# Which of an expert's 64 rows its tokens take: ranks dealt with a step of eight

**Profiler page.** One profiled execution on the slowest core, in us unless ns is written; L12 is line 12 of the kernel. 1 busy time (PEld: TensorE's weight loads), 2 busy tenths in 40 slices (PEclk: granted clock), 3 DMA queues, 4 the chain that ended last, 5 costly groups with the idle time before them and its releaser, 6 DMA issues. The chain is left out here.

```text
span 1871.8 us, 29986 instructions
## 1 busy us (share of the span) xinstructions
PE 1724.1 (92%) x12438; PEld 1155.0 (62%) x12438; DVE 959.9 (51%) x1633; ACT 514.3 (27%) x974; POOL 397.9 (21%) x403
## 2 busy tenths in 40 slices
PE   7999988889899999999999999899999789898887
PEld 3554478777788888788888888654443223233332
DVE  2675875556478888923488889543141010011014
ACT  4222643441354545300311111540131101101101
POOL 0000007610388887500010111200000000000000
PEclk9999998999999999999999999999999898898999
DMA  9453034204332222232485422502869999999996
GB/s 360 179 193 147 12 90 105 56 7 171 145 135 90 91 86 75 104 109 78 154 325 206 119 90 91 185 29 106 345 242 390 423 425 426 426 426 427 424 425 285
DMA packets 81579, 383.82 MB, mean 205 GB/s; under 512 B 34330, under 2 KB 37402, under 8 KB 55456
## 3 DMA queue, kind: packets, MB, share of 16 engines
q1 hardware_dynamic: 71328, 354.23, 49.1%
q0 software_dynamic: 6816, 26.25, 3.8%
q10 hardware_dynamic: 3296, 1.38, 0.3%
HBM read 363.57 MB, written 23.59 MB: 207 GB/s over the span
## 5 line engine op out<-in xcount | busy, mean ns | idle before, releaser
L4056 PE MATMUL psum<-mem 128*64 128x512 f32 x1504 | 352.3, 625 | 7.6 <-ACT mem L4112 2.5
L2102 PE MATMUL psum<-mem 128*128 128x256 f32 x1232 | 267.5, 379 | 4.6 <-ACT mem L380 3.5
L2102 PEld LDWEIGHTS psum<-mem 128*128 128x128 f32 x1232 | 232.3, 189 | 39.8 <-ACT mem L380 4.3
L4056 PEld LDWEIGHTS psum<-mem 128*64 128x64 f32 x1504 | 110.8, 143 | 227.6 <-issue 220.6
L3072 PE MATMUL psum<-mem 128*128 128x256 f32 x896 | 196.9, 381 | 3.2 <-DVE mem L3253 2.6
L3072 PEld LDWEIGHTS psum<-mem 128*128 128x128 f32 x896 | 170.0, 190 | 30.0 <-issue 5.2
L2212 DVE SCALAR_TENSOR_TENSOR psum<-mem,psum 128x512 f32<-128x512 f32 x220 | 150.3, 747 | 0.0
L1683 PE MATMUL psum<-mem 128*128 128x256 f32 x594 | 133.5, 385 | 4.0 <-POOL mem L1665 1.8
L1683 PEld LDWEIGHTS psum<-mem 128*128 128x128 f32 x594 | 113.4, 192 | 22.9 <-issue 3.9
L2059 POOL TENSOR_TENSOR mem<-mem 128x512 f32<-128x512 f32 x88 | 111.9, 1284 | 55.1 <-ACT mem L2082 55.1
L701 PE MATMUL psum<-mem 128*128 128x512 f32 (+1 forms) x336 | 119.0, 513 | 0.0
(11 more groups left out here) (470 smaller groups left out, 2649.6 us busy)
## 6 DMA issues: line engine op xcount, KB each, us to landing
mem<-in_w_gate SPq DMA_DIRECT2D x28, 2048.0 KB, 27.2
mem<-in_w_upe SPq DMA_DIRECT2D x28, 2048.0 KB, 21.7
mem<-in_w_downe SPq DMA_DIRECT2D x28, 2048.0 KB, 24.0
mem<-in_ada SPq DMA_DIRECT2D x32, 1024.0 KB, 6.7
mem<-in_w_up SPq DMA_DIRECT2D x22, 1024.0 KB, 4.8
mem<-in_ada POOLq DMA_DIRECT2D x16, 1024.0 KB, 7.2
mem<-in_w_in_g SPq DMA_DIRECT2D x12, 1024.0 KB, 5.1
mem<-in_w_down SPq DMA_DIRECT2D x16, 704.0 KB, 4.1
```

The costliest lines, as they stand in the source:

```text
L2102: ins = pe.matmul(bank, w[:, i], rhs[:, i], start=first and i == 0, stop=last and i == self.N - 1, skip_group_check=True)
L4056: last = pe.matmul(bank[halves[h], :], xs[:, kt, halves[h]], pair[h][0][:, kt, cols], start=kt == 0, stop=kt == (4 if name == "w_downe" el ...
```

**Starting point.**

| | before |
|---|---|
| median of three runs | 1875.72 us (1874.11 to 1876.65) |
| the profiled execution | 1873.73 us |
| its span, first to last instruction | 1871.8 us |
| mean granted TensorE clock | 0.969 |
| TensorE / VectorE / ScalarE / GpSimd busy | 92% / 51% / 27% / 21% of the span |
| DMA queue q1, q0 | 354.23 MB, 26.25 MB |
| mean DMA rate over the span, over its last ten slices but one | 205 GB/s, 423 to 427 GB/s |

**Task.**

```
g_idx = argmax(g_logits); top_v, top_i = top_k(e_sel, 2)
flat_e = g_idx*8 + top_i                    # 512 tokens x 2 = 1024 assignments, 32 experts
y = (silu(xb @ w_g[e]) * (xb @ w_u[e])) @ w_d[e]      # D = 1024, D_EXPERT = 512
out = zeros((T, D)).at[row_tok].add(ys)
```

**Modification.** Two instructions on VectorE read their source through another view; nothing is added, taken away or moved on any engine.

```diff
-        step(dve, dve.tensor_copy(order[:, 0], k.c("iota", 0, SUBROWS)), wait=False)
-        step(dve, dve.tensor_scalar(order[:, 1], k.c("iota", 0, SUBROWS), -1.0, SUBROWS - 1.0, MUL, ADD), wait=False)
+        by_block = order.rearrange("p h (b j) -> p h b j", j=SUBROWS // 8)
+        ranks_of = k.c("iota", 0, SUBROWS).rearrange("p (j b) -> p b j", j=SUBROWS // 8)
+        step(dve, dve.tensor_copy(by_block[:, 0], ranks_of), wait=False)
+        step(dve, dve.tensor_scalar(by_block[:, 1], ranks_of, -1.0, SUBROWS - 1.0, MUL, ADD), wait=False)
```

**After the run.** Run time stayed within half a per cent, up by 0.26%.

| | before | after |
|---|---|---|
| median of 14 runs each | 1876.26 us | 1881.69 us |
| ratio of the runs, 95% interval | | 1.0026 (1.0018 to 1.0034) |
| profiled execution, its span | 1873.73, 1871.8 us | 1880.81, 1878.7 us |
| TensorE's waits for gathers | 52.9 us | 59.0 us |

The change costs 5.4 us at the medians, 4.9 us (3.4 to 6.4) by the ratio; 5.25 us were forecast. The two profiled spans differ by 6.9 us, but 1.5 us of that lies ahead of the changed instructions (the first of them starts at 1374.66 us, before at 1373.16) and has nothing to do with them.

A forecast was written before the change was run, and what follows sets the result against it. The weight stream, set by its fullest DMA engine, was taken as the bound: 5.25 us for 35 rows, 0 for gathers and strided reads, on 1875.72 us makes 1881.0 us; 80% range 1876.5 to 1885.5.

The forecast's parts named there:

- The end hangs on the weight stream, by a hair: At the last `in_w_gate`, the weight stream was said to decide over TensorE's gather path by 1.74 us.
- Engines have partitions in fours: Indirect transfers: each engine moves four consecutive partitions and the four 32 further; fullest engine 172 rows before, 207 after.
- blocks of eight: Rival map for indirect transfers: engine i moves partitions 8i to 8i + 7; 13.1 us faster, 1862.6 us; chance 4%.
- interleaving: Rival map for indirect transfers: engine p mod 16 moves partition p; 2.9 us slower, 1878.6 us; chance 7%.
- The fullest engine counts, not the sum: A weight tile lands when the slowest of 16 engines is done, so the engine with most to move sets the end.
- 35 rows at 0.15 us: Weight stream: the fullest engine moves 207 filled rows for 172, 35 more at 0.15 us each, 5.25 us later.
- The gathers' 3.0 us lie beside the stream: TensorE's gather waits: 20 more rows on pairs' fullest engines, 3.0 us, parallel to the stream's 4.2 us; taken as 0.
- rival 4: Longer gathers hold back the stream, or TensorE's pauses lower its clock: 3.0 us or more on top, 1884 us; chance 15%.

The follow-up runs named there:

- e5: Kernel before, with only a quarter of turn 4's two `w_downe` tiles loaded, so a shorter weight stream: ratio 0.9973 to the kernel before.
- e10: The changed kernel run again, unaltered, as the base beside e9: ratio 1.0031 to the kernel before.
- e1: Kernel before, with ranks dealt so that eight consecutive ranks lie on eight engines by the map in fours: ratio 0.9983, 3.2 us faster.
- e2: Kernel before, with ranks packed so that one engine gets eight consecutive ranks before the next gets any: ratio 1.0073, 13.7 us slower.
- e3: Kernel before, with the change made for the first expert of each turn alone: ratio 1.0031, 5.8 us slower.
- e9: Changed kernel, with 647 more rows read in gathers of turns 4 to 15 by the eight light engines alone: ratio 1.0019 to the kernel before.
- e6: Changed order with the same part of turn 4's `w_downe` left out as in e5: ratio 1.0007 to the kernel before, 6.4 us slower than e5.
- e8: Order of e2 with the same part of turn 4's `w_downe` left out as in e5: ratio 1.0031 to the kernel before, 10.9 us slower than e5.

**Why the prediction was right.**

- *The end hangs on the weight stream, by a hair.* Right for the kernel before: e5. For the changed kernel only in part. In the profile after, TensorE waits 2.37 us for the last `in_w_gate`, where 2 to 4 were forecast. In e10, the same kernel, it does not wait for it at all: the last `down` and three quarters of the last `gate_up` run as 80 matmuls without a pause, since TensorE itself is that late, and of the last turn's weights only `in_w_upe` and `in_w_downe` are waited for, 0.92 and 0.28 us.

```profile
1824.12 17.42 PE L4058 MATMUL psum<-mem 128*64 128x512 f32 x80 [1.38 <-DVE mem L4144]
1842.45 3.66 PE L4058 MATMUL psum<-mem 128*64 128x512 f32 x16 [0.92 <-DMA mem<-in_w_upe]
```

- *Engines have partitions in fours.* Right. e1, e2 and e3 come out as it says, where blocks of eight and interleaving fail at e2, and e9 fills the eight engines that it names as idle. The rule of the Trainium skill, "DMA: Bandwidth & Descriptors", section The descriptor swizzle, holds here for indirect transfers too. The sentences on the same page that the prediction set against it do not apply here: eight partitions per engine is a count, which the map in fours has too, and the other split is given for some direct copies only.
- *The fullest engine counts, not the sum.* Right: e9 (647 rows for nothing), and e3 by a narrow margin (half the rows, the whole loss). The prediction's first paragraph read a mean DMA share of 1.01 as room for no further transfer; e9 shows that there was room on the light engines. It also gave 5 us as the time that the tiles waited for at the end need alone; the last `in_w_downe` goes out in pieces of 1 MB, so half of that, which only strengthens its point that they stand in line.
- *35 rows at 0.15 us.* The size is right: 4.6 us at the last gate weights for 4.2 counted, 5.4 at the sums for 5.25. In the profile after, the last part came about otherwise than I said, so that its 5.4 is in part luck: `last_down` no longer waits for `in_w_downe`; from the last gate weights to the sums it takes 26.0 us instead of 25.1, as the 64 matmuls behind the wait (the trace has 64 in one `gate_up`, 32 for each of its two products) take 15.67 us instead of 14.25, with the granted clock at 0.60 in one window where it was 1.00. In e10 the wait for `in_w_downe` is there, and TensorE goes on with it at 1852.44 us, 5.2 us later than before when the 0.8 us that `order` is filled later is taken off:

```profile
1852.44 3.66 PE L4103 MATMUL psum<-mem 128*64 128x512 f32 x16 [0.28 <-DMA mem<-in_w_downe]
```

- *The gathers' 3.0 us lie beside the stream.* The size was too small, and the place holds in one profile only. The waits grew by 6.1 us in the profile after, by 8.0 in e10 (to 60.9), and by 4.1 between e5 and e6, whose times lie 6.4 us apart. In the profile after this did not reach the end, since the stream was late by more than TensorE was; in e10 TensorE is the later one up to the last `in_w_upe`. So the two paths became late by about as much, and taking this term as 0 did no harm because either of them gives about 5 us: that is luck. The prediction also said that gathers do not lengthen where the fullest engine already has 16 rows; the one that took 15.44 us takes 16.62:

```profile
1530.18 16.62 DMA mem<-h_rows,mem
```

By fours one engine has 16 rows in that pair before, and eight have 16 after; whether that is the reason, no run tests. Nor do the gathers follow the rows as closely as the prediction read it: gather 14, which is not on the chain of the earlier trace rows, took 15.1 us with 8 rows on the fullest engine of its pair, more than the 14.59 us of one with 12.

- *The delays add up* (rival 4). Not in the change as a whole, at 5.4 us, though the profile after shows the lower clock that this rival named. In e2 perhaps: 13.7 us for 10.2, which lies just below the interval, and its profile has the same slower matmuls after a wait, 1.4 us. With the stream shortened by 7.4 us the same order loses 7.9 us of the 13.7, as if the stream had decided it all; but that difference is uncertain by some 4 to 5 us, and so does not exclude the 4 to 5 us of the other reading that e8 was run for. The rest of the 3.5 us stays open.

**What to carry to other kernels.**

Where transfers saturate the DMA engines, count the work per engine, not per queue: here a tile whose filled rows lay unevenly cost what its fullest engine moved, and rows for the others were free (e9). Before spreading rows over engines, find which partitions share one; here the DMA share at the end of the stream and orders made to tell the maps apart showed it. Where two paths run nearly level, a gain on one alone is worth only what lies between them (7.4 us off the stream gained 5.1), and a loss on both is hard to assign to one: the changed order cost 6.4 us with the stream shortened and 5.4 without.

**What the runs showed of the hardware.**

Engines that run out do not speed up the others: at a share of 0.52 the core moves 213 GB/s, 25.6 per busy engine, and at 1.01 it moves 426, 26.4 per engine. A skipped row of an indirect DMA still leaves a packet (288 per pair, with 62 filled rows or 181), and 119 filled rows in place of skipped ones account for 17.9 us of engine time, 0.15 us each. I had not expected the gathers to answer so strongly: TensorE waited 6.1 and 8.0 us more in the two profiles of the changed kernel, where the rows of the fullest engine account for 3.0.
